# Four more homes in a ring of weight slabs, two used once and two for good, given by a table

**Trace summary.** How to read it: one execution, slowest core, us unless ns; L and a number is a source line. 1 busy time by engine, 2 the same in 40 slices (tenths; PEclk the granted TensorE clock), 3 DMA queues, 4 the chain that set the end, 5 groups by cost and what they waited for, 6 DMA issues and landing times.

```text
span 1241.5 us, 15672 instructions; the slowest of 8 cores (1232.8 to 1241.5 us)
## 1 busy us (share of the span) xinstructions
PE 1113.8 (90%) x6574; PEld 880.6 (71%) x6574; DVE 811.0 (65%) x853; ACT 638.1 (51%) x657; POOL 39.1 (3%) x118
## 2 busy tenths in 40 slices
PE   5899999999999999999879899998998787867776
PEld 3788788888888888888656788676666555544444
DVE  4685546364533354423788775897998787777777
ACT  5532222223112332234777875786877666666665
POOL 6000000000001200000000000000000000000000
PEclk9799999999999999899889999989988999999999
DMA  8454233232342145117899993999999999999995
GB/s 258 170 161 149 99 136 105 100 136 72 133 137 100 70 136 170 68 68 253 286 343 333 346 352 104 314 346 346 332 346 341 335 345 337 338 343 341 335 345 179
DMA packets 45240, 285.83 MB, mean 230 GB/s; under 512 B 8929, under 2 KB 8945, under 8 KB 11122
## 3 DMA queue, kind: packets, MB, share of 16 engines
q1 hardware_dynamic: 42496, 282.17, 66.1%
q10 hardware_dynamic: 2674, 2.67, 0.7%
HBM read 284.29 MB, written 0.52 MB: 229 GB/s over the span
## 4 chain that ended last, share of the span: by engine, by line
PE 57%; DMA 21%; DVE 15%; ACT 5%; issue 1%; SPq 1%; DVEq 0%; POOLq 0%; ACTq 0%
DMA ring_raw<-in_w_mlp_down_dram 16%; DVE ring L1993 11%; PE slab_ps L610 10%; PE slab_ps L612 9%; PE slab_ps L611 9%; PE slab_ps L642 6%; PE mix_ps L1007 4%; DMA ring_raw<-in_w_mlp_up_dram 4%; PE mix_ps L1004 3%; ACT ring_hi L1391 3%; PE slab_ps L1017 2%; PE mix_ps L1017 1%; DMA w_raw<-in_w_first_dram 1%; PE mix_ps L1047 1%; PE slab_ps L1007 1%
## 5 line engine op out<-in xcount | busy, mean ns | idle before, releaser
L1993 DVE TENSOR_TENSOR ring<-ring_raw,ring_hi 128x2048 fp32r<-128x2048 f32 x207 | 466.3, 2288 | 82.0 <-ACT ring_hi L1391 81.7
L1391 ACT ACTIVATE ring_hi<-ring_raw 128x2048 fp32r<-128x2048 f32 (+1 forms) x209 | 394.9, 1908 | 108.2 <-DMA ring_raw<-in_w_mlp_down_dram 63.0
L610 PE MATMUL slab_ps<-act,w_hi 128*128 128x512 f32 (+1 forms) x496 | 213.9, 431 | 13.2 <-DVE act L1605 13.2
L612 PE MATMUL slab_ps<-act,w_lo 128*128 128x512 f32 (+1 forms) x496 | 197.4, 398 | 0.0
L611 PE MATMUL slab_ps<-act,w_hi 128*128 128x512 f32 (+1 forms) x496 | 197.0, 397 | 0.0
L1007 PE MATMUL mix_ps<-ring,st 128*128 128x512 f32 x400 | 127.8, 433 | 10.3 <-DVE ring L1993 9.2
L1004 PE MATMUL mix_ps<-ring_hi,st 128*128 128x512 f32 x400 | 124.5, 425 | 10.0 <-ACT ring_hi L1391 5.1
L610 PEld LDWEIGHTS slab_ps<-act,w_hi 128*128 128x128 f32 (+1 forms) x496 | 94.1, 190 | 35.9 <-issue 18.7
L612 PEld LDWEIGHTS slab_ps<-act,w_lo 128*128 128x128 f32 (+1 forms) x496 | 94.0, 189 | 22.9 <-issue 1.0
L1007 PEld LDWEIGHTS mix_ps<-ring,st 128*128 128x128 f32 x400 | 78.4, 207 | 43.5 <-DVE ring L1993 29.1
L611 PEld LDWEIGHTS slab_ps<-act,w_hi 128*128 128x128 f32 (+1 forms) x496 | 94.5, 190 | 16.5 <-issue 1.7
(11 more groups left out here) (397 smaller groups left out, 1314.3 us busy)
## 6 DMA issues: line engine op xcount, KB each, us to landing
ring_raw<-in_w_mlp_up_dram SPq DMA_DIRECT2D x64, 1024.0 KB, 25.9
ring_raw<-in_w_mlp_down_dram SPq DMA_DIRECT2D x64, 1024.0 KB, 33.5
w_raw<-in_w_first_dram SPq DMA_DIRECT2D x30, 1024.0 KB, 5.6
own_raw<-in_w_first_dram SPq DMA_DIRECT2D x26, 1024.0 KB, 5.6
ring_raw<-in_w_mix_out_dram SPq DMA_DIRECT2D x16, 1024.0 KB, 10.8
ring_raw<-in_w_cross_q_dram SPq DMA_DIRECT2D x16, 1024.0 KB, 14.6
ring_raw<-in_w_key_t_dram SPq DMA_DIRECT2D x16, 1024.0 KB, 13.4
ring_raw<-in_w_value_dram SPq DMA_DIRECT2D x16, 1024.0 KB, 10.0
```

The lines of the kernel that those rows point to most:

```text
L610: mm(ps, wh, xh, start=first, stop=False)
L612: return mm(ps, wl, xh, start=False, stop=last)
L1391: fn(ring_hi[g % HI][:, lo:up], ring_raw[g % RING][:, lo:up], ACT.Copy).then_inc(on["wide_hi"], 1)
L1993: tt(ring[g % RING][:], ring_raw[g % RING][:], f32(ring_hi[g % HI][:]), ALU.subtract).then_inc(on["wide_lo"], 1)
```

**Timings so far.**

| | before |
|---|---|
| time, median of 3 executions | 1245.63 us (1243.72 to 1273.89) |
| the profiled execution's own time | 1243.23 us |
| its span on the slowest core | 1241.5 us (cores: 1232.8 to 1241.5) |
| granted TensorE clock, by core | 0.947 to 0.96 |
| TensorE, VectorE, ScalarE busy | 90%, 65%, 51% of the span |
| loads by SyncE | 285.83 MB in all, mean 230 GB/s |
| chain of waits by engine | PE 57%, DMA 21%, DVE 15%, ACT 5% |
| chain of waits, largest line | DMA ring_raw<-in_w_mlp_down_dram 16% |
| one slab of the ring | 1024.0 KB |

**Computes.**

```python
def hybrid_mixer(h, cos, sin, w_in, ..., w_out):
    proj = jnp.einsum('bsd,de->bse', h, w_in)
    ...
    y = jnp.concatenate([y_ret, y_gla, y_sb, y_dn], axis=-1)
    return jnp.einsum('bse,ed->bsd', y, w_out)

def cross_attention(h, m, w_q, w_kv, w_o):
    q = jnp.einsum('bsd,de->bse', h, w_q).reshape(b, s, N_CROSS_HEADS, CROSS_HEAD_DIM)
    k, v = jnp.split(jnp.einsum('bmd,de->bme', m, w_kv), 2, axis=-1)
    ...
    scores = jnp.einsum('bshd,bmhd->bhsm', q, k) * CROSS_HEAD_DIM ** -0.5
    p = jax.nn.softmax(scores, axis=-1)
    o = jnp.einsum('bhsm,bmhd->bshd', p, v).reshape(b, s, D_MODEL)
    return jnp.einsum('bse,ed->bsd', o, w_o)

def squared_relu_mlp(h, w_up, w_down):
    u = jax.nn.relu(jnp.einsum('bsd,df->bsf', h, w_up))
    return jnp.einsum('bsf,fd->bsd', u * u, w_down)

h = rms_norm(x, ln_mix);   x = x + hybrid_mixer(h, ...)
h = rms_norm(x, ln_cross); m = rms_norm(mem, ln_mem); x = x + cross_attention(h, m, ...)
h = rms_norm(x, ln_mlp);   x = x + squared_relu_mlp(h, w_mlp_up, w_mlp_down)
return rms_norm(x, ln_final)
```

**Modification.** The ring gets four more homes. One lies over `st` (the stack of the queries, the key products' stationary operand), and one over `key_st` (the stack of the folded keys); each is used for one slab. Two lie over `mem_n` (the memory's rows) and stay in the ring from then on. Which home a slab has, how often the home was filled before, and which product has to end ahead of the load, stand in three tables (`HOME`, `LANDED`, `BEHIND`); `ALSO_FOR` says which slab opens a new home and what it waits for. The remaining edits replace `g % RING` by `HOME[g]`.

```diff
     RING_AT = [*(OWN_RAW_AT + 8192 * (SLOT[w] - NARROW_RAW) for w in OWN_AT[-2:]), DEAD_AT, DEAD_AT + 8192,
                RET_AT, *(RAW_AT + 8192 * (n % NARROW_RAW) for n in (28, 29)), KV_AT + 8192,
                RAW_AT + 8192 * (30 % NARROW_RAW), *(RAW_AT - 8192 * j for j in (3, 2, 1)), KV_AT + 2 * 8192]
+    ALSO_AT = [KV_AT, PARTS_AT, RET_AT + 8192, RET_AT + 16384]
     HI_AT = [KV_AT + 12 * 2048, HIGH_AT + 8192, HIGH_AT]
     RING, HI = 13, 3
 
     EARLY_VALUES = [KT - 7, KT - 5, KT - 3]
 
     EARLY_SPLITS = {KT - 5: HI, KT - 3: HI + 1}
+
+    ALSO_FOR = {FIRST[VALUE] + RING: ("wide_used", FIRST[VALUE]), FIRST[VALUE] + RING + 1: ("scored", NH),
+                FIRST[VALUE] + RING + 5: ("attended", KT // 2), FIRST[VALUE] + RING + 6: ("attended", KT // 2)}
+    HOME, LANDED, BEHIND = [], [], []
+    free = [(0, home) for home in range(RING)]
+    for g in range(FIRST[-1]):
+        behind, home = (0, RING + list(ALSO_FOR).index(g)) if g in ALSO_FOR else free.pop(0)
+        HOME.append(home)
+        LANDED.append(16 * HOME.count(home))
+        BEHIND.append(behind)
+        if home not in (RING, RING + 1):
+            free.append((g + 1, home))
 
     TAIL = DFF // P - KT
...
-        ring_from = [16] * 4 + [0] * (RING - 8) + [16 * SLOT.count(j) for j in range(4)]
+        ring_in += [ctx.enter_context(nc.semaphore(f"also_in{j}")) for j in range(len(ALSO_AT))]
+        ring_from = [16] * 4 + [0] * (RING - 8) + [16 * SLOT.count(j) for j in range(4)] + [0] * len(ALSO_AT)
...
-        ring_raw = [at(place, f"ring_raw{j}", [P, D]) for j, place in enumerate(RING_AT)]
-        ring = [at(place, f"ring{j}", [P, D], F32R) for j, place in enumerate(RING_AT)]
+        ring_raw = [at(place, f"ring_raw{j}", [P, D]) for j, place in enumerate(RING_AT + ALSO_AT)]
+        ring = [at(place, f"ring{j}", [P, D], F32R) for j, place in enumerate(RING_AT + ALSO_AT)]
...
                     if g == RING - 1:
                         sp.wait_ge(on["heads_done"], 4 * NH + 1)
-                    if g >= RING:
-                        sp.wait_ge(on["wide_used"], g - RING + 1)
-                    sp.dma_start(ring_raw[g % RING][:], wide_slab(e, i)).then_inc(ring_in[g % RING], 16)
+                    if g in ALSO_FOR:
+                        sp.wait_ge(on[ALSO_FOR[g][0]], ALSO_FOR[g][1])
+                    if BEHIND[g]:
+                        sp.wait_ge(on["wide_used"], BEHIND[g])
+                    sp.dma_start(ring_raw[HOME[g]][:], wide_slab(e, i)).then_inc(ring_in[HOME[g]], 16)
...
-                act.wait_ge(ring_in[g % RING], ring_from[g % RING] + 16 * (g // RING + 1))
+                act.wait_ge(ring_in[HOME[g]], ring_from[HOME[g]] + LANDED[g])
```

More of the change, by code:

```diff
@@ L975, in tail_product @@
                 operands_ready(DOWN, i)
-                for ready, part in (("wide_hi", ring_hi[g % HI][:]), ("wide_lo", ring[g % RING][:])):
+                for ready, part in (("wide_hi", ring_hi[g % HI][:]), ("wide_lo", ring[HOME[g]][:])):
                     for kk in range(4):
@@ L1006, in wide_product @@
                 for b in range(4):
-                    last = mm(wide(e, b)[:], stationary(e, i, b), ring[g % RING][:, b * S:(b + 1) * S], start=False,
+                    last = mm(wide(e, b)[:], stationary(e, i, b), ring[HOME[g]][:, b * S:(b + 1) * S], start=False,
                               stop=i == SIZE[e] - 1)
@@ L1390, in wide_hi @@
                 for lo, up in zip(cuts, cuts[1:]):
-                    fn(ring_hi[g % HI][:, lo:up], ring_raw[g % RING][:, lo:up], ACT.Copy).then_inc(on["wide_hi"], 1)
+                    fn(ring_hi[g % HI][:, lo:up], ring_raw[HOME[g]][:, lo:up], ACT.Copy).then_inc(on["wide_hi"], 1)
             def copy_products(e):
@@ L1992, in wide_lo @@
                 if g < FIRST[DOWN + 1] - 1:
-                    tt(ring[g % RING][:], ring_raw[g % RING][:], f32(ring_hi[g % HI][:]), ALU.subtract).then_inc(
+                    tt(ring[HOME[g]][:], ring_raw[HOME[g]][:], f32(ring_hi[g % HI][:]), ALU.subtract).then_inc(
                         on["wide_lo"], 1)
@@ L1997, in wide_lo @@
                     dve.wait_ge(on["wide_hi"], g + 1 + h)
-                    tt(ring[g % RING][:, at], ring_raw[g % RING][:, at], f32(ring_hi[g % HI][:, at]), ALU.subtract).then_inc(
+                    tt(ring[HOME[g]][:, at], ring_raw[HOME[g]][:, at], f32(ring_hi[g % HI][:, at]), ALU.subtract).then_inc(
                         on["wide_lo"], 1)
```

**Predicted.** The prediction took the weights' stream to bound the last stretch. Two slabs at 3.1 us gave 6.2 us, plus 0.8 us for small gaps: 1245.6 - 7.0 = 1238.6 us, between 1233 and 1244.5.

**Effect.** Faster: a run takes 0.62% less time than it did.

| | before | after |
|---|---|---|
| time, median of 7 executions | 1246.56 us (1243.47 to 1273.89) | 1238.65 us (1236.44 to 1240.39) |
| ratio, after to before | | 0.9938, 95% interval 0.9923 to 0.9953 |
| cores' spans in the profiled execution | 1232.8 to 1241.5 us | 1225.4 to 1236.1 us |
| granted TensorE clock, by core | 0.947 to 0.96 | 0.961 to 0.973 |
| loads by SyncE | 285.83 MB | 285.83 MB |

The change makes the kernel faster by 7.7 us, with an interval of 5.9 to 9.6 (the ratio times 1246.56 us). Executions in which one die was disturbed are left out of every ratio and of every mean of spans here.

The account below looks back on a forecast made before the run.

Parts of the forecast that it names:

- The stream of weights bounds the last stretch: From 1050 us on, DMA engines 1.00 busy at 338 GB/s, 3.10 us per slab; a slab landing earlier brings the end forward.
- Two of the four homes open inside the hole, and two behind it: Between 740 and 770 us: slabs may go at 744.15 and 755.01; the memory's rows open after the product ending at 767.29.
- The memory's rows add depth to a stream that is already full, so that they are worth nothing: Behind the hole: two homes wait for the whole weighted sum and add depth to a full stream; four slots worth two slabs.
- The sum, 6.2 us for two slabs and 0.8 us for small gaps behind the hole: In and just behind the hole: two slabs at 3.1 us give 6.2 us, plus an estimated 0.8 us for small gaps.
- The size: Whole kernel: 7.0 us off 1245.6 us, giving 1238.6 us; within 2% was given 0.95.

**Why the prediction was right, and where a step of it missed.**

The prediction was 1238.6 us, and 1238.65 was measured. The main cause of the gain, as far as the traces show it, is that two slabs are now loaded into the hole, the stretch in which the stream of weights had stood still, between the keys' last product and the first value product. The mean idle time of the DMA engines from 740 to 760 us fell from 17.1 to 8.8 us, and between the last scores and the first value product 1.06 slabs are moved per core where there were 0.00. About one slab's worth of the fall in idle time is not the change's: in the trace after, the stream reached the keys' last product with one slab more still to move. Behind the stretch the stream is ahead by two slabs: counted from the first value product, value slab 28 (the first being 0) lands 6.2 us earlier than before, and 5.5 us earlier in a second trace of the change. With nothing loaded in the stretch and only the two homes over the memory's rows, the ratio to the kernel before was 0.9990 (0.9959 to 1.002).

- **The stream of weights bounds the last stretch**: right. After the change its DMA share from 1050 to 1150 us is 1.00 at 341 GB/s, and the chain still ends on a DMA wait, 32.69 us. The Trainium skill, in "HBM Reference", section "Specifications (TRN2)", says that two cores share one memory stack, and that each gets about 358 GB/s when both stream. The trace has less, 338 to 341 GB/s at a share of 1.00, and the measurement decides: a slab takes 3.1 us.
- **Two of the four homes open inside the hole, and two behind it**: right. On the slowest core SyncE waited 9.9 us for the scores and then for the first value product, and only 1.4 us for the weighted sum. It issued the fifteenth value slab at 753.28 us, just after the scores had ended at 753.25, and the slab had landed at 758.29. The Trainium skill, in "DMA: Bandwidth & Descriptors", section "Anatomy of one DMA — SWDGE (gpsimd) path", says of transfers that GpSimd issues that DMA engines do not wait on semaphores, and that any wait happens on the issuing sequencer. These waits of SyncE's queue agree.
- **The memory's rows add depth to a stream that is already full, so that they are worth nothing**: this step missed. Alone they brought nothing that could be measured. Beside the stacks they keep one of the two slabs. With the stacks alone the ring falls back to 13 homes from value slab 28 on. That slab waits for the last value product, and the next one for the first output product, 10.2 us later on the core looked at. The stream is idle for 2.4 us from 800 to 820 us (mean of the cores), and by 840 us 0.86 of a slab is lost on that core against one with the full change. On the mean of the cores the stacks alone are 5.9 and 6.3 us ahead of the kernel before at value slab 28 in two traces, and 2.1 and 2.2 us at slab 35, where the full change is still 5.8 and 5.2 us ahead. In the times it shows once cores are compared at like granted clock: in two ranges of it, on a third chip, the full change was 6.2 and 6.8 us under the kernel before, and the stacks alone 3.6 and 4.4. By the ratios of whole executions, 0.9965 and 0.9972, the two were not told apart.
- **The sum, 6.2 us for two slabs and 0.8 us for small gaps behind the hole**: the two slabs are there, but the 0.8 us is not. In the first 20 us after the first value product the stream moved 5.38 slabs before and 5.46 after, which is under 0.3 us, because the sixteenth value slab and the two behind it still wait for one value product each. The gaps close when three loads go out at once: with the two homes over the stacks opened only at the end of that product it moved 5.77 slabs.
- **The size**: 7.0 us was forecast. Here 7.7 us was measured (5.9 to 9.6), and on the third chip 4.4 (2.7 to 6.0). That the median came within 0.1 us of the forecast is partly luck. In the profiled executions the first value product ended at 763.1 us before and 760.9 after (means of the cores), and the change touches nothing ahead of that hole. From there to the end the mean core took 473.5 us before and 470.5 after.
- **What stays open**: the lead of two slabs does not last to the end. At the last slab it is 3.3 us, and 2.6 in the second trace of the change; the two traces of the stacks alone have 2.5 us there and 0.4 us behind the kernel before, so this figure scatters by some 3 us from trace to trace (the kernel before was traced on one chip only). Part of the loss shows as a slightly slower stream behind the hole, 338.7 GB/s from 800 to 1200 us in place of 340.4, and 338.8 in the second trace of the change, which is about 2 us in 400. The added depth is not the reason: with all four homes, but the two over the stacks opened only at the end of the first value product, the stream moved 340.8, and with the memory's rows alone 340.2. Why it is slower stays open. That late kernel was 4.1 us under the kernel before (ratio 0.9967, 0.9949 to 0.9986), though nothing was loaded in the hole. At like clock it was 1.6 and 2.7 us under, and the gaps that it closes behind the hole are 0.55 slab in 50 us, 1.7 us. The hole's own length changes with the clock, too, so that a single profile doesn't split the 7.7 us to the last one.

**What to carry to other kernels.**

Where a stream bounds the end, look for its idle stretches and count how many buffers come free inside each: in these runs each of those bought one transfer, and two buffers that came free behind the stretch bought nothing measurable alone. A lead won in one pause has to be carried over the next one, so the depth must last until consumption has caught up; follow the table of which product a load waits for through the next pause before pricing a buffer that is used once. Compare cores at like granted clock when the change is worth less than the clock's scatter.

**What the runs showed of the hardware.**

A core's stream is faster while another pauses. In the kernel with the first home alone, core 1 moved 401 GB/s from 740 to 750 us at a share of 0.99, on its own windows. Core 0 had its own hole in the same stretch, each core's time counting from its own start:

```profile
740.00:750.00 10.00, 9.63 (x73) 9.27 (x73) 4.05 (x7) 2.54 (x8) 0.00 (x0) 1.00 0.12 37
```

It moved 37 GB/s. Later, with every core streaming, both move about 341. The Trainium skill, in "HBM Reference", section "Specifications (TRN2)", gives about 425 GB/s for a core that streams alone; the 401 here lies between that and the shared rate. A hole that falls at different times on the cores is therefore partly used by others, so a slab in it may be worth somewhat less than 3.1 us; no run put a price on that.

Cores at a lower granted clock took longer by about as much as the change gains. On the third chip of these runs the kernel before took 1241.7 us on cores with a clock of 0.950 to 0.966, and 1237.3 on those of 0.966 to 0.980. In the profile before, core 0 was granted 0.50, the lower of the two levels (1.2 of 2.4 GHz), from 743.0 to 749.8 us. From 735.9 to 743.0, at 1.00, TensorE was busy for 6.03 of 7.1 us; at 0.50 it was busy throughout, and then it had 1.00 again. Its hole (from the keys' last product to the first value product), from 740.03 to 766.15, took 26.1 us, where core 5, at 1.00 throughout, took 23.1.
